# The sample rows' state update moves into the compression block, and the odd w_out is loaded in the sparse attention

## The diff under test

`StateUpdate` holds the second half of the old sample recurrence. The state and its product are views of `x`, so `x` can't hold `o_w_out` then, and the load of it goes from the projection to GpSimd's queue in the sparse attention. The nine long operations are placed between VectorE's copies of the sequences, one after each of sequences 1 to 7 and two after the last, and the normalisation follows them. `rms` of the compression shares the tile `sq`.

```diff
@@ stage_rwkv_sample
-        S = tile_of(nc, c, "rs_S", [R, HD, HD])
-        big = tile_of(nc, c, "rs_big", [R, HD, HD])
...
+        (q_stored,) = bounced = signals(nc, c, "q_stored")
         with nc.Block() as block:
 
             @block.sync
             def _(sp):
                 sp.dma_start(G["s_rq"], I.q[0:NB, :, :]).then_inc(q_stored, 16)
...
                 sp.wait_ge(q_stored, 16)
...
+        clear_signals(nc, bounced)
+
+class StateUpdate:
...
+        self.S = x[0:R, 0:4, :].rearrange("p a n -> p (a n)").rearrange("p (v k) -> p v k", k=HD)
+        self.big = x[0:R, 4:8, :].rearrange("p a n -> p (a n)").rearrange("p (v k) -> p v k", k=HD)
...
+    def load(self, sp, G):
+        for b in range(NB):
+            sp.dma_start(self.v7[b * NH:(b + 1) * NH, :, :], G["s_rq"][b].rearrange("i (h d) -> h i d", d=HD))\
+              .then_inc(self.q_spread, 16)
+        sp.dma_start(self.S, G["state_c_wkv"][0].rearrange("b h v k -> (b h) v k")).then_inc(self.s_loaded, 16)
+        for b in range(NB):
+            rows = slice(b * NH, (b + 1) * NH)
+            for i, src in enumerate((G["c_ln_w"][0].rearrange("(h d) -> h d", d=HD),
+                                     G["c_ln_b"][0].rearrange("(h d) -> h d", d=HD), G["c_r_k"][0])):
+                sp.dma_start(self.ln[rows, i, :], src).then_inc(self.s_loaded, 16)
+        sp.dma_start(G["c_shift_s"][0], self.z[Z_S:Z_S + NB, 0:P_C]).then_inc(self.stored, 16)
+
+    def store(self, sp, G):
+        sp.wait_ge(self.state_made, 1)
+        sp.dma_start(G["c_wkv_s"][0].rearrange("b h v k -> (b h) v k"), self.S).then_inc(self.stored, 16)
+        sp.wait_ge(self.row_made, 1)
+        sp.dma_start(G["s_rows_c"], self.sa[:, 1, :]).then_inc(self.stored, 16)
+        sp.wait_ge(self.stored, 48)
+
+    def decay(self, act):
+        act.wait_ge(self.q_spread, 16 * NB)
+        act.activation(self.v7[:, RQ_SW, :], self.v7[:, RQ_SW, :], ACT.Exp, scale=-DECAY).then_inc(self.decay_made, 1)
+
+    def update(self, dve, step, n):
...
+        if n == 0:
+            dve.wait_ge(self.q_spread, 16 * NB)
+            dve.wait_ge(self.s_loaded, 16 * (1 + 3 * NB))
+            dve.wait_ge(self.decay_made, 1)
+            step(dve.tensor_tensor(big, S, over_v(RQ_KK), ALU.mult), chain)
+        if n == 1:
+            step(dve.tensor_reduce(sa[:, 0, :], big, AX.X, ALU.add, negate=True), chain)
...
@@ stage_compress
+                U.load(sp, G)
                 sp.wait_ge(w_cleared, 2)
...
                 load_pages(sp, 0)
+                U.store(sp, G)
...
+                    if s == 1:
+                        U.decay(act)
+                U.root(act)
                 act.wait_ge(kc_made, 1)
...
                         copy_bank(dve.tensor_copy, s, i).then_inc(copied_dve, 1)
+                    if s >= 1 and s < CSEQ - 1:
+                        U.update(dve, step, s - 1)
+                for n in range(CSEQ - 2, U.BIG):
+                    U.update(dve, step, n)
+                U.normalise(dve, step)
                 for a, dst, made in ((0, kc, kc_made), (1, vT, vT_made)):
...
@@ stage_nsa_prompt (GpSimd)
+                view = G["o_w_out"][0].rearrange("(k p) n -> p k n", p=P)
+                for k in range(0, KC, 2):
+                    pool.dma_start(G["x"][:, k:k + 2, :], view[:, k:k + 2, :]).then_inc(w_out_loaded, 16)
                 for u in range(TILES):
...
+                        if u == 0 and k == 1:
+                            pool.wait_ge(w_out_loaded, 64)
                         if u == 0 and k % 2:
                             X.scale(pool, h)
...
@@ build_program
-                stage_project(nc, G, W, G["z_odd"][LEAD:Z_S], G["z_odd"][Z_S:Z_S + NB], w_out=G["o_w_out"][0])
+                stage_project(nc, G, W, G["z_odd"][LEAD:Z_S], G["z_odd"][Z_S:Z_S + NB])
```

More of the change, by code:

```diff
@@ L3435, in stage_rwkv_sample @@
     z = G["z_odd"]
-    R = NB * NH
     with ExitStack() as c:
@@ L3469, in _ @@
                 sp.dma_start(G["s_rq"], I.q[0:NB, :, :]).then_inc(q_stored, 16)
[L3470 to L3475, removed]
@@ L3476, in _ @@
-                sp.dma_start(G["c_shift_s"][0], z[Z_S:Z_S + NB, 0:P_C]).then_inc(stored, 16)
-                sp.wait_ge(q_stored, 16)
[L3478 to L3531, removed]
@@ L3532, in stage_rwkv_sample, with __init__, root, over_v @@
-        clear_signals(nc, sems)
+                sp.wait_ge(q_stored, 16)
+        clear_signals(nc, bounced)
+class StateUpdate:
+    BIG = 9
+    def __init__(self, nc, c, G):
+        R = NB * NH
+        x = G["x"]
+        self.R, self.z = R, G["z_odd"]
+        self.S = x[0:R, 0:4, :].rearrange("p a n -> p (a n)").rearrange("p (v k) -> p v k", k=HD)
+        self.big = x[0:R, 4:8, :].rearrange("p a n -> p (a n)").rearrange("p (v k) -> p v k", k=HD)
+        self.v7 = tile_of(nc, c, "rs_q", [R, 7, HD])
+        self.ln = tile_of(nc, c, "rs_ln", [R, 3, HD])
+        self.sa = tile_of(nc, c, "rs_sa", [R, 4, HD])
+        self.st = tile_of(nc, c, "rs_st", [R, 4])
+        self.sems = signals(nc, c, "q_spread s_loaded decay_made chain sq_made rms_made state_made row_made stored")
+        (self.q_spread, self.s_loaded, self.decay_made, self.chain, self.sq_made, self.rms_made, self.state_made,
+         self.row_made, self.stored) = self.sems
+    def load(self, sp, G):
[18 more added lines that the diff above has]
+        act.activation(self.v7[:, RQ_SW, :], self.v7[:, RQ_SW, :], ACT.Exp, scale=-DECAY).then_inc(self.decay_made, 1)
+    def root(self, act):
+        act.wait_ge(self.sq_made, 1)
+        act.activation(self.st[:, 2:3], self.st[:, 1:2], ACT.Sqrt).then_inc(self.rms_made, 1)
+    def update(self, dve, step, n):
+        S, big, sa, v7, chain = self.S, self.big, self.sa, self.v7, self.chain
+        full = [self.R, HD, HD]
+        def over_v(i):
+            return v7[:, i, :].unsqueeze(1).broadcast_to(full)
+        if n == 0:
[5 more added lines that the diff above has]
+            step(dve.tensor_reduce(sa[:, 0, :], big, AX.X, ALU.add, negate=True), chain)
+        if n == 2:
+            step(dve.tensor_tensor(S, S, over_v(RQ_SW), ALU.mult), chain)
+        if n == 3:
+            step(dve.tensor_tensor(big, sa[:, 0, :].unsqueeze(2).broadcast_to(full), over_v(RQ_B), ALU.mult), chain)
+        if n == 4:
+            step(dve.tensor_tensor(S, S, big, ALU.add), chain)
+        if n == 5:
+            step(dve.tensor_tensor(big, v7[:, RQ_V, :].unsqueeze(2).broadcast_to(full), over_v(RQ_K), ALU.mult), chain)
+        if n == 6:
+            step(dve.tensor_tensor(S, S, big, ALU.add), self.state_made)
+        if n == 7:
+            step(dve.tensor_tensor(big, S, over_v(RQ_R), ALU.mult), chain)
+        if n == 8:
+            step(dve.tensor_reduce(sa[:, 1, :], big, AX.X, ALU.add), chain)
+    def normalise(self, dve, step):
+        sa, st, v7, ln, chain = self.sa, self.st, self.v7, self.ln, self.chain
+        yv, t = sa[:, 1, :], sa[:, 2, :]
+        step(dve.tensor_reduce(st[:, 0:1], yv, AX.X, ALU.add), chain)
+        step(dve.tensor_scalar(st[:, 0:1], st[:, 0:1], 1.0 / HD, None, ALU.mult), chain)
+        step(dve.tensor_scalar(yv, yv, st[:, 0:1], None, ALU.subtract), chain)
+        step(dve.tensor_tensor(t, yv, yv, ALU.mult), chain)
+        step(dve.tensor_reduce(st[:, 1:2], t, AX.X, ALU.add), chain)
+        step(dve.tensor_scalar(st[:, 1:2], st[:, 1:2], 1.0 / HD, GN_EPS, ALU.mult, ALU.add), self.sq_made)
+        dve.wait_ge(self.rms_made, 1)
+        step(dve.reciprocal(st[:, 3:4], st[:, 2:3]), chain)
+        step(dve.scalar_tensor_tensor(yv, yv, st[:, 3:4], ln[:, 0, :], ALU.mult, ALU.mult), chain)
+        step(dve.tensor_tensor(yv, yv, ln[:, 1, :], ALU.add), chain)
+        step(dve.tensor_tensor(t, v7[:, RQ_R, :], v7[:, RQ_K, :], ALU.mult), chain)
+        step(dve.tensor_tensor(t, t, ln[:, 2, :], ALU.mult), chain)
+        step(dve.tensor_reduce(st[:, 0:1], t, AX.X, ALU.add), chain)
+        step(dve.scalar_tensor_tensor(yv, v7[:, RQ_V, :], st[:, 0:1], yv, ALU.mult, ALU.add), chain)
+        step(dve.tensor_tensor(yv, yv, v7[:, RQ_G, :], ALU.mult), self.row_made)
@@ L3564, in stage_compress @@
         sq = tile_of(nc, c, "cmp_sq", [P, CCOLS])
-        rms = tile_of(nc, c, "cmp_rms", [P, CCOLS])
+        rms = sq
         rstd = tile_of(nc, c, "cmp_rstd", [P, CCOLS])
@@ L3568, in stage_compress @@
         v4T = tile_of(nc, c, "cmp_v4T", [P, P // NCMP, NCMP])
+        U = StateUpdate(nc, c, G)
         t_ps = [bank_of(nc, c, f"cmp_t_ps{i}", [P, 512]) for i in range(4)]
@@ L3684, in _ @@
             def _(dve):
+                step = InOrder(dve)
                 dve.wait_ge(peT, 1)
@@ L3714, in _ @@
                                          ALU.mult, ALU.mult)
-        clear_signals(nc, sems + more_loaded, more_loaded)
+        clear_signals(nc, sems + more_loaded + U.sems, more_loaded)
 ZQ = O_Q
@@ L3820, in stage_nsa_prompt @@
                                "keys_copied c_summed c_shifted c_exp c_ready c_T c_copied c_pv c_out chain masks_made "
```

(6 more changed lines are left out.)

## The program it belongs to

```python
def step(S, inp):                       # S: 8 samples x 8 heads x 64 x 64
    r_t, w_t, k_t, v_t, kk_t, a_t = inp
    sa = jnp.einsum('bhvk,bhk->bhv', S, -kk_t)
    S = (S * w_t[:, :, None, :] + sa[..., None] * (kk_t * a_t)[:, :, None, :]
         + v_t[..., None] * k_t[:, :, None, :])
    return S, jnp.einsum('bhvk,bhk->bhv', S, r_t)
...
yn = ((y - y_mean) * lax.rsqrt(y_var + GN_EPS)).reshape(b, t, RWKV_DIM) * ln_w + ln_b
bonus = (jnp.sum(r * k * r_k.astype(f32), axis=-1, keepdims=True) * v).reshape(b, t, RWKV_DIM)
out = (yn + bonus) * g
...
def nsa_compress(rows, pe, w):
    blk = rows[:, :nc * CMP_BLOCK].reshape(b, nc, CMP_BLOCK, N_KV_HEADS, HEAD_DIM) + pe[:, None, :]
    return jnp.einsum('bnrhd,rde->bnhe', blk, w.reshape(CMP_BLOCK, HEAD_DIM, HEAD_DIM))
...
out = jnp.concatenate([o_c, o_d], axis=-1) @ w_out
```

## Where the time went without the edit

| what | value |
|---|---|
| time, median of 3 runs | 4805.67 us (4796.9 to 4806.1) |
| the profiled execution: its own time, its span | 4809.34 us, 4807.7 us |
| busy share of the span: PE, VectorE, ScalarE, GpSimd | 75%, 36%, 19%, 13% |
| granted TensorE clock, mean | 0.843 |
| DMA, mean over the span | 114 GB/s |
| SyncE's small loads at the start of compression, last one issued | 3138.2 us |
| transposes of the first sample's pages start on PE | 3159.84 us |
| sparse attention: first rows tile `zt` issued, first used | 3261.55, 3266.22 us |
| load of `o_w_out` issued in the projection; the last matmuls there | 2347.2, 2395 us |
| first scaling of `x` by the gate in the sparse attention | 3294.09 us |

### Its profile

The page is one execution under the profiler, slowest core; times in us unless marked ns, Lnnn a source line. Parts: engine busy times, 40 slices in busy tenths (PEclk is TensorE's granted clock), DMA queues, the critical chain, the costliest instruction groups (busy, mean ns, idle before and its releaser), DMA issues. The chain is left out here.

```text
span 4807.7 us, 48514 instructions
## 1 busy us (share of the span) xinstructions
PE 3604.7 (75%) x15687; PEld 2231.4 (46%) x15688; DVE 1754.6 (36%) x3910; ACT 907.7 (19%) x1691; POOL 629.5 (13%) x829
## 2 busy tenths in 40 slices
PE   5998467786139999399969999154888954499994
PEld 2343345563024444144458887143667741244442
DVE  3000588962641111500056664424444422411113
ACT  1000222221010000200033331013343410200001
POOL 0000522223000000100021111023211110000001
PEclk8999577788569999699979988575899977599997
DMA  6663211003157962411220000131010023675563
GB/s 231 233 205 137 93 41 51 35 25 93 52 214 273 321 221 82 163 65 67 87 74 32 16 32 1 43 102 52 19 36 19 15 89 108 254 254 201 188 216 134
DMA packets 229082, 549.38 MB, mean 114 GB/s; under 512 B 31185, under 2 KB 88361, under 8 KB 221964
## 3 DMA queue, kind: packets, MB, share of 16 engines
q1 hardware_dynamic: 200416, 460.45, 27.8%
q0 software_dynamic: 16768, 52.57, 3.2%
q10 hardware_dynamic: 11696, 33.81, 1.9%
HBM read 465.42 MB, written 93.45 MB: 116 GB/s over the span
## 5 line engine op out<-in xcount | busy, mean ns | idle before, releaser
L822 PE MATMUL z_ps<-w_cols,featT 128*128 128x438 f32 (+1 forms) x1664 | 635.8, 539 | 3.6 <-PEq L114 3.6
L822 PEld LDWEIGHTS z_ps<-w_cols,featT 128*128 128x128 f32 x1664 | 313.2, 191 | 330.4 <-issue 330.4
L2538 PE MATMUL g_ps<-wg,xT 128*128 x736 | 328.5, 600 | 1.7 <-ACT xT L2567 0.8
L2555 PE MATMUL y_ps<-wd,hT 128*128 x736 | 326.8, 597 | 1.3
L2538 PE MATMUL u_ps<-wu,xT 128*128 x736 | 323.4, 592 | 0.0
L849 DVE COPY z_cols<-z_ps 128x438 f32<-128x438 f32 (+1 forms) x52 | 32.1, 618 | 658.4 <-PE z_ps L822 546.3
L2595 DVE TENSOR_TENSOR hid<-sg,u_ps 128x512 f32<-128x512 f32 x46 | 31.6, 688 | 609.1 <-PE u_ps L2538 609.1
L1155 ACT ACTIVATE lg<-lg,nmax 128x128 f32<-128x128 f32 (+7 forms) x192 | 143.6, 748 | 570.1 <-DVE nmax L1140 549.6
L993 PE MATMUL side_ps<-x,featT 128*128 128x256 f32 x896 | 240.2, 428 | 0.0
L1140 DVE CUSTOM_DVE_ANT_0 lg<-lg_ps,biased 128x128 f32<-128x128 f32 (+7 forms) x192 | 139.0, 725 | 256.1 <-PE lg_ps L1114 217.6
L2538 PEld LDWEIGHTS g_ps<-wg,xT 128*128 128x128 f32 x736 | 141.5, 193 | 180.6 <-issue 180.6
(11 more groups left out here) (745 smaller groups left out, 5686.1 us busy)
## 6 DMA issues: line engine op xcount, KB each, us to landing
wg<-in_w_expert_gate SPq DMA_DIRECT2D x32, 2048.0 KB, 8.2
wu<-in_w_expert_up SPq DMA_DIRECT2D x32, 2048.0 KB, 9.5
wd<-in_w_expert_down SPq DMA_DIRECT2D x32, 2048.0 KB, 9.8
w_ada_later<-in_w_ada SPq DMA_DIRECT2D x40, 1024.0 KB, 5.3
y_slots<-y_rows ACTq DMA_DIRECT2D x46, 512.0 KB, 8.0
cx<-z_even SPq DMA_DIRECT2D x24, 512.0 KB
w_cols<-in_o_w_in SPq DMA_DIRECT2D x12, 886.0 KB, 6.8
z_odd<-z_cols SPq DMA_DIRECT2D x48, 221.5 KB
```

The costliest lines, as they stand in the source:

```text
L822: last = pe.matmul(acc[q % 4][:, 0:n], featT[:, k, m * P:(m + 1) * P], w[i % 2][:, k, 0:n], start=(k == 0), stop=(k == KC - 1))
L2538: last = pe.matmul(ps[:, :], xT[:, j, :], wt[:, ring, j, :].rearrange("p one f -> p (one f)"), start=(j == 0), stop=(j == KC - 1))
L2555: last = pe.matmul(y_ps[:, cols], hT[:, f, :], X.down[:, ring, f, cols] .rearrange("p one f -> p (one f)"), start=(f == 0), stop=(f == FC ...
```

## Forecast, written ahead of the run

The prediction took a serial stretch between the store of q and compression as the cost: -60.7 us for its removal, +22 within the block, +2.5 for sharing in the sparse attention, sum -36, so 4769.5 us, range 4753 to 4786.

## Measured

Change in run time: -0.74%.

The changed kernel takes 4768.18 us (median of 4 runs, 4764.56 to 4777.43) against 4805.89 us for the kernel before; the ratio is 0.9926, 95% interval 0.9913 to 0.9939. The time lies 1.3 us under the predicted 4769.5 us and inside the range 4753 to 4786. The other two experiments (the load of the state left out, and the pause) ran on another chip, where the kernel before took 4806.09 us; they are compared by their ratios to it. So the gain is 38 us in one session and 29 us in the other; the profiled execution (span 4775.8 us) and that of before (4807.7 us) differ by 31.9 us.

The account below looks back on a forecast made before the run.

Parts of the forecast that it names:

- The serial block goes: Between the store of q and compression: only that store and its wait stay, so compression starts some 60.7 us earlier.
- The pages come later: Start of the compression block: SyncE issues the update's loads first, 14.8 us, filling 3.2 us idle; pages come 11.6 us later.
- VectorE's long operations between the copies: Compression's samples: one long operation per sample, seven ahead of the last copies; with the page delay, sums start 22 us later.
- Under the sums the rest is free: Compression's sums: the last two updates and the normalisation, 13 us, lie under 31 us of sums and cost nothing.
- w_out: Its load leaves the projection, gaining nothing; in the sparse attention 4 MB beside the first rows tile cost 2.5 us.
- The strongest way to the other side: Page issues stalled under seven long operations (31 us), w_out waited for in full (20 us): 4820 us; slower overall 0.03.

## Review

### Why the prediction was right, and where single terms were off

**The main cause.** The second half of the sample recurrence was a serial block, 63.8 us from its store of q (the vectors of the sample rows) to the start of the compression. In 16.9 us of these q and the state were stored and loaded, and the decay made from them; in 40.0 us VectorE went through nine operations of 4.4 us; 3.8 us were the normalisation, and 3.1 us led to the next block. PE stood idle throughout, and the compression behind it waited. In the compression block VectorE had room: before, it was busy for 16.6 of the 42.1 us from the first sample's transposes to the sums (the matmuls with the compression's weights), and nearly idle for the 31 us of the sums. Of the 63.8 us, 4.1 remain, in which q is stored to DRAM and waited for; and from the start of the compression to the first rows tile of the sparse attention it is 19.4 us more. From the store of q to that tile it is 150.5 us instead of 190.8: 40.3 us less. With only the load of w_out moved, and the update in its old block, the kernel took 4803.78 us against 4803.68 us, so none of the gain is shown to be the load's.

**The serial block goes: right, 1 us too much.** I forecast a start 60.7 us earlier, with 3.1 us left for the store of q, read from the later row store; it took 4.1 us, and 59.7 us were won.

**The pages come later: right in direction, 11.6 us forecast, 7.8 us measured** (the first sample started 33.2 us after the block instead of 25.4). This term was mis-sized. I took 14.8 us for SyncE's issues of the update's loads and they took 13.3, and the first page's issue was followed by the transposes after 6.1 us instead of 8.3. Its cause was wrong or at least incomplete too: I read the delay from SyncE's issues alone. With ScalarE issuing these loads the weights were issued 7.0 us after the block's start again, yet the first sample started at 33.6 us, no earlier, and the issues of the weights grew from 8.8 to 19.0 us; without the 1 MB of state beside them they took 9.2 us and the first sample started at 26.3 us. So the transfer of the state set the pages' arrival there, and lifting the issues gave nothing. That the issues would have held the pages by themselves isn't shown.

**VectorE's long operations between the copies: right mechanism, about 10.5 us forecast, 7.8 us measured** (first sample to sums 49.9 us instead of 42.1). I put 6.65 us on a round of one long operation and the two copies of a sample; it took 6.2 to 6.3, since two copies in a row took 1.99 us and not 2.2. With six of the long operations left out the stretch fell to 43.9 us, and PE waited for the pages again.

**Under the sums the rest is free: right.** The last two operations and the normalisation ended at 3174.8 us, 13.1 us after the sums began, and VectorE then waited for PE.

**Not forecast: the sums themselves, 2.4 us.** They take 33.7 us instead of 31.3. In their first 8.3 us the granted clock was 0.71, at 0.50 in the first 4.3 us, and it was 1.00 from the start in the kernel before. Before, PE's last burst ended 0.4 us ahead of the sums; now PE has a burst every 6.3 us and waits 3.7 us just before them. The Trainium skill, "TensorE: Matmul & The Clock Gate", section "What's actually happening", has the clock follow how busy PE has been of late, with the lower level as the resting one; these two kernels' rows agree. That the new wait is the cause isn't shown: with only the load of w_out moved, and no such wait, the sums began at 0.50 as well and took 32.1 us, and in the six profiles with any of the update between the copies they took 33.0 to 34.0 us. Another 1.3 us went between the end of the sums and the first rows tile.

**w_out: right on the projection, 2.5 us too much in the sparse attention.** The first use of the rows tile came 4.8 us after its issue, 4.7 before, and the first scaling of `x` 32.7 us after it, 32.5 before, so w_out wasn't waited for. The load alone made no difference to the time.

**Not forecast: the sparse attention, 5.8 us.** It took 623.4 us instead of 617.6, in both profiles of the changed kernel. It is not the 4 MB: with only w_out moved it took 613.0 us. Nor is it the update's move as such: with nothing added to the changed kernel but a small pause, 1.7 us net, ahead of it, it took 615.2 us, by a granted clock of 0.84 and 0.95 in two stretches of 100 us in which the changed kernel had 0.78 and 0.90. Over the whole stage, with the same 2728 matmuls, the clock was 0.87 where it took 623.4 to 623.8 us and 0.88 or 0.89 where it took 613.0 to 617.6. By the Trainium skill, "TensorE: Matmul & The Clock Gate", section "What's actually happening", the clock gate's transitions aren't tied to the kernel's start, so the same work can meet them elsewhere; that agrees with tiles of equal work that take 67.0 or 72.4 us. What sets how the stage meets them is open, and that the pause did it isn't shown: it was profiled in an execution whose stages ahead of the store of q were 7.5 to 8.9 us faster than in the changed kernel's two profiles.

**The strongest way to the other side did not come.** It had GpSimd's page issues stand still under VectorE's long operations and w_out waited for in full, and the time at 4820 us. During VectorE's operation from 3118.29 to 3122.71 GpSimd issued on at its old pace, one page each 1.1 us:

```profile
3118.20 0.54 POOL L3617 DMA_DIRECT2D cmp_rows<-in_cache_d_cmp  x1 [0.91 <-issue]
3119.34 0.55 POOL L3617 DMA_DIRECT2D cmp_rows<-in_cache_d_cmp  x1 [0.60 <-issue]
3120.48 0.54 POOL L3617 DMA_DIRECT2D cmp_rows<-in_cache_d_cmp  x1 [0.59 <-issue]
```

**The sum.** Forecast for the block: -60.7 + 22 = -38.7 us; measured: -59.7 + 7.8 + 7.8 + 2.4 + 1.3 = -40.4 us. Forecast with the sparse attention: -36. In the profiled executions the sparse attention added 5.8, the unchanged stages ahead of the block 3.8, and those behind it -1.3: -32 us. The measured medians, -37.7 us and -28.6 us in two sessions, lie on both sides of the forecast, so that the 1.3 us between the forecast and the first median is partly luck: three terms given back (the pages, the long operations and w_out) were forecast 9.0 us too large together, and 9.5 us (the sums, the way to the first tile and the sparse attention) were not foreseen.

### What to carry to other kernels

A stage in which one engine works alone can be nearly removed if its work fits into another stage, here 59.7 of 63.8 us, but what that stage grows by must be taken off: here 19.4 us, so that two thirds were left. Look for the waits of that engine, place long operations one at a time, and price each round as the long operation plus what the engine already does there. Before moving loads to another engine to save issue time, look at the share of the DMA engines in that stretch; here it was 0.88 before the change and 0.87 after it with 1 MB more to move, and a free issuer changed nothing. And a gain of less than one per cent is best read from the stretch that was edited, since the unchanged stages moved by several microseconds: the stages ahead of the edit by up to 9.3 us, and the sparse attention behind it with the granted clock.

### What was not expected of the hardware

- The unchanged stages ahead of the store of q ended at 3065.6 to 3075.0 us in the eight profiles, 9.3 us apart, at the same work but for the load of w_out, which only the kernel before has there (it ended at 3070.7).
- From the third tile on, the tiles of the sparse attention fall on few lengths: the third took 66.3, 67.0, 69.6, 70.3 or 72.4 us, and the last one took 77.2 us in each profile, with the clock in that stretch at 1.00.
- Four loads that SyncE issued in 8.8 us took 19.0 us to issue while ScalarE issued 33 others, one of them 1 MB, and 9.2 us again when that one was left out.
